# In two attention loops, the copies and scores of the pair after next are put ahead of the turned outputs of the current pair

## The chip, the core and the metric

The kernel runs on one core of one Trainium2 chip. The metric is the device time of one execution in microseconds (us). A run here is one timed execution; the profile is one more execution, with the hardware profiler on. The engines named below are TensorE (PE, with PEld for its weight loads), VectorE (DVE), ScalarE (ACT), GpSimd (POOL) and SyncE (SP), which only issues loads.

## What is computed

Two transformer-like blocks run one after the other on 256 tokens of width 2048, in float32. The change touches only the two attentions of the first block. Each has 8 heads and 256 keys.

```python
def differential_attention(q, k, v, lam, rel_bias):
    logits = jnp.einsum('bqhcd,bkhcd->bchqk', q_blk, k) * scale     # two maps (c) a head
    logits = logits + bias
    p = jax.nn.softmax(logits, axis=-1)
    a = p[:, 0] - lam32 * p[:, 1]
    return jnp.einsum('bhqk,bkhe->bqhe', a, v)      # then rms_norm over each head's 128 outputs

def latent_attention(q, k, v):                      # 192-wide q and k: 128 plus a rotated tail of 64
    logits = jnp.einsum('bqhd,bkhd->bhqk', q_blk, k) * scale
    p = jax.nn.softmax(logits, axis=-1)
    return jnp.einsum('bhqk,bkhd->bqhd', p, v)
```

The outputs of both attentions, side by side, are multiplied by `w_out`; feed-forward layers and the second block follow.

## The kernel before

Every engine has one program, written out by hand, which it runs from top to bottom. Semaphores join the programs. Each large matrix product is made of three products of split operands (`x_hi`, `x_lo` with `w_hi`, `w_lo`): ACT writes `w_hi` (L1139), DVE writes `w_lo` (L1743), PE multiplies (L547). Weights come in by SP through four `raw` slots. The input modulation (`w_ada`) is summed on DVE in pieces called folds (L1763); a fold frees its `raw` slot.

The attentions work by pairs of heads: pairs 0 to 3, and within a pair heads s=0 and s=1, which have their own PSUM banks and their own part of `staged`, `stT`, `lg` and `turned`. The loop over i has pair i as the current one; at the same time it works on pair i+1 ("ahead 2", counted in heads) and pair i+2 ("ahead 4"). The steps of one pair, in the order in which its data go:

1. DVE stages the normalized q and k (`stage_diff` L1956; `stage_mla` L2109 to L2114).
2. PE turns them (`turn_diff` L701; `turn_mla` L767, L769), that is, transposes them into PSUM.
3. ACT copies them to `stT` (`begin_diff` L1314, L1315; `begin_mla` L1395 to L1397) and raises `head_taken`. In this document these are **the copies**.
4. PE makes **the scores** (L714; L780, L781) and raises `head_scored`.
5. DVE takes the largest of each row (`scores_diff` L1971, L1972; `max_mla` L2099, with one fold ahead of each head) and raises `head_max`.
6. ACT makes the exponentials (L1325; L1403). In the differential attention DVE then mixes the two maps (`mix_diff` L1978 to L1986).
7. PE turns the weights (L676), ACT copies them (L1309), PE multiplies them by the values (L686).
8. The outputs are scaled: in the differential attention with squares on ACT (L1334), roots on POOL (L2788, L2789) and DVE (L1994); in the latent one on DVE (L2133).
9. PE turns the outputs (`turn_out`, L693): **the turned outputs**, signalled by `head_oT`.
10. ACT writes `x_hi` from them (`high_diff` L1341, L1342; `high_mla` L1414); DVE then writes `x_lo` (L1961 in `end_diff`, `end_mla`) and raises `head_done`, for which step 7 of the next pair waits on PE.

DVE's program, which the change leaves alone, has this order in each iteration of the differential attention, and nearly the same one in the latent one:

```python
            for i in range(HD // 2 - 1):
                if i < HD // 2 - 2:
                    for s in range(2):
                        stage_diff(i, s, 2)
                scores_diff(i, 2)
                scale_diff()
                work("a")
                mix_diff(2)
                end_diff(i)
```

Only two of the iterations, i=0 and i=1, have a pair after next; so only those hold what the change moves. SP waits for the last `head_done` before it loads the next folds' weights into `ring`, and POOL before it loads `x1`.

Of the kernel before, what the change touches and what calls it, by code (L numbers as in the profile page):

```python
# [43 lines left out]
HD = 8  # L44
# [122 lines left out]
def build(nc, t, out):  # L167

    ctx = ExitStack()
    with ctx:  # L170
# [45 lines left out]
        def col(name, k=0, n=1):  # L216
            at = ROWS[name][0] + k
            return cols[:, at:at + n]
# [267 lines left out]
        def _(pe):  # L486
# [210 lines left out]
            def turn_diff(ahead):  # L697
                for s in range(2):
                    pe.wait_ge(head_staged, pl.at("head", ahead + s + 1))
                    for j in range(4):  # L700
                        last = pe.transpose(psum[:, 4 * s, j * P:(j + 1) * P], staged[:, s, j, :], ident[:, :])  # L701
                    last.then_inc(head_turned, 1)

            def score_diff(ahead):
                for s in range(2):
                    pe.wait_ge(head_taken, pl.at("head", ahead + s + 1))
                    if ahead:
                        pe.wait_ge(head_max, pl.at("head", ahead + s - 1))
                    elif s == 1:
                        pe.wait_ge(ada_taken, pl.at("ada", 1))  # L710
                    for c in range(2):
                        half = slice(64 * c, 64 * c + 64)
                        for a in range(TT):
                            last = pe.matmul(psum[:, 4 * s + 1 + c, a * SEQ:(a + 1) * SEQ], stT[half, s, 0, a * P:(a + 1) * P],  # L714
                                             stT[half, s, 0, SEQ:2 * SEQ], start=True, stop=True)
                    last.then_inc(head_scored, 1)

            def weigh_diff(i):
                for s in range(2):
                    turn_weights(s, lg[:, s, 0, :], head_mixed, pl.at("head", s + 1))  # L720
                for s in range(2):
                    weigh(s, stT[:, s, 1, :], lambda kt: proj[:, kt, i * 256 + 2048 + s * P:i * 256 + 2048 + (s + 1) * P],
                          pl.at("head", s + 1), 4 * s + 3)

            def turn_out_diff():
                for s in range(2):
                    turn_out(s, staged[:, s, 4:6, :], pl.at("head", s + 1), 4 * s + 3)

            def first_latent():

                begin(c_hi, c_lo, 0, 2)
                multiply(C_Q[0])
# [9 lines left out]
            for i in range(HD // 2):  # L742
                weigh_diff(i)
                if i < HD // 2 - 2:
                    turn_diff(4)
                elif i == HD // 2 - 1:
                    first_latent()
                turn_out_diff()
                if i < HD // 2 - 2:
                    score_diff(4)  # L750
                pl.step("head", 2)
            pe.wait_ge(head_done, pl.at("head", 0))

# [9 lines left out]
            def turn_mla(ahead):  # L763
                for s in range(2):
                    pe.wait_ge(head_staged, pl.at("head", ahead + s + 1))
                    for j in range(4):
                        pe.transpose(psum[:, 4 * s, j * P:(j + 1) * P], staged[:, s, j, :], ident[:, :])  # L767
                    for j in range(4):
                        last = pe.transpose(psum[0:64, 4 * s + 3, j * P:(j + 1) * P],  # L769
                                            staged[:, s, 4 + j // 2, (j % 2) * 64:(j % 2) * 64 + 64], ident[:, :])  # L770
                    last.then_inc(head_turned, 1)

            def score_mla(ahead):
                for s in range(2):
                    pe.wait_ge(head_taken, pl.at("head", ahead + s + 1))
                    if ahead:
                        pe.wait_ge(head_exp, pl.at("head", ahead + s - 1))
                    for a in range(TT):
                        to = psum[:, 4 * s + 2, a * SEQ:(a + 1) * SEQ]
                        pe.matmul(to, stT[:, s, 0, a * P:(a + 1) * P], stT[:, s, 0, SEQ:2 * SEQ], start=True, stop=False)  # L780
                        last = pe.matmul(to, turned[0:64, s, a * P:(a + 1) * P], turned[0:64, s, SEQ:2 * SEQ], start=False, stop=True)  # L781
                    last.then_inc(head_scored, 1)

            def weigh_mla(i):
                for s in range(2):
                    turn_weights(s, lg[:, s, 0, :], head_exp, pl.at("head", s + 1))
                for s in range(2):
                    weigh(s, stT[:, s, 1, :], lambda kt: kvm[:, kt, i * 512 + s * 256 + P:i * 512 + (s + 1) * 256],
                          pl.at("head", s + 1), 4 * s + 1)

            def turn_out_mla():
                for s in range(2):
                    turn_out(s, scaled_mla[:, s, :, :], pl.at("head", s + 1), 4 * s + 1)

            def first_out():

                pe.wait_ge(head_exp, pl.at("head", 2))
                multiply(A8)
                begin(x_hi, x_lo, 0, 8)
                multiply("gg")  # L800
# [5 lines left out]
            for i in range(HD // 2):  # L806
                weigh_mla(i)
                if i < HD // 2 - 2:
                    turn_mla(4)
                elif i == HD // 2 - 1:  # L810
                    first_out()
                turn_out_mla()
                if i < HD // 2 - 2:
                    score_mla(4)
                pl.step("head", 2)
            multiply("gg")
            sum_ada()
# [303 lines left out]
        def _(act):  # L1121
# [189 lines left out]
            def begin_diff(ahead):  # L1311
                for s in range(2):
                    act.wait_ge(head_turned, pl.at("head", ahead + s + 1))
                    act.activation(stT[:, s, 0, 0:SEQ], psum[:, 4 * s, 0:SEQ], ACT.Identity, scale=col("g_q_diff"))  # L1314
                    act.activation(stT[:, s, 0, SEQ:2 * SEQ], psum[:, 4 * s, SEQ:2 * SEQ], ACT.Identity,  # L1315
                                   scale=col("g_k_diff")).then_inc(head_taken, 1)
# [21 lines left out]
            def high_diff(i):  # L1338
                for s in range(2):
                    act.wait_ge(head_oT, pl.at("head", s + 1))  # L1340
                    pl.link(act.activation(turned[:, s, 0:SEQ], psum[:, 4 * s + 3, 256:512], ACT.Identity, scale=comb[:, 2, 0:1]))  # L1341
                    act.activation(x_hi[:, i * 2 + s:i * 2 + s + 1, :], turned[:, s, 0:SEQ].unsqueeze(1), ACT.Copy).then_inc(head_high, 1)  # L1342
# [5 lines left out]
            for i in range(HD // 2 - 1):  # L1348
                square_out()
                weights_diff(2)  # L1350
                high_diff(i)
                if i < HD // 2 - 2:
                    begin_diff(4)
                pl.step("head", 2)
                pl.step("norm", 2)
            split(C_Q[0])
# [35 lines left out]
            def begin_mla(ahead):  # L1392
                for s in range(2):
                    act.wait_ge(head_turned, pl.at("head", ahead + s + 1))
                    act.activation(stT[:, s, 0, 0:SEQ], psum[:, 4 * s, 0:SEQ], ACT.Identity, scale=col("g_q_mla"))  # L1395
                    act.activation(stT[:, s, 0, SEQ:2 * SEQ], psum[:, 4 * s, SEQ:2 * SEQ], ACT.Identity, scale=col("g_k_mla"))
                    act.activation(turned[0:64, s, :], psum[0:64, 4 * s + 3, :], ACT.Copy).then_inc(head_taken, 1)  # L1397
# [9 lines left out]
            def take_weights_mla():  # L1407
                for s in range(2):
                    take_weights(s, stT[:, s, 1, :], pl.at("head", s + 1))

            def high_mla(i):
                for s in range(2):
                    act.wait_ge(head_oT, pl.at("head", s + 1))
                    act.activation(x_hi[:, i * 2 + 8 + s:i * 2 + 9 + s, :], psum[:, 4 * s + 1, 256:512].unsqueeze(1),  # L1414
                                   ACT.Copy).then_inc(head_high, 1)
# [4 lines left out]
            for i in range(HD // 2 - 1):  # L1420
                take_weights_mla()
                weights_mla(2)
                high_mla(i)
                if i < HD // 2 - 2:
                    begin_mla(4)
                pl.step("head", 2)
            split(A8 + S0)
            take_weights_mla()
# [1509 lines left out]
```

## Time and profile before

| | |
|---|---|
| median of 3 runs | 2298.05 us (2292.43 to 2299.0) |
| the profiled execution | 2293.86 us, of which the span is 2292.0 us |
| busy share of the span | PE 94%, DVE 68%, ACT 43%, POOL 7% |
| differential attention | 361 to 431 us of the span |
| latent attention | 464 to 536 us of the span |

Most of the span is L547, the large products. In the attentions the engines take turns on small pieces, and the time is set by the chain of waits rather than by one engine's work.

### The profile page before, as it was taken

The numbers are of one execution on the slowest core, as the hardware profiler recorded it, in microseconds if no ns is written. First come the engines' busy times: TensorE is split into PE (matmuls) and PEld (weight loads), VectorE is DVE, ScalarE is ACT, GpSimd is POOL, SyncE is SP. The second block draws the span as 40 slices with busy tenths as digits, with TensorE's granted clock in tenths as the row PEclk, the third lists the DMA queues.
The fourth block names the chain that finished last, engine by engine and source line by source line (L and its number), as shares of the span: only waits on it lengthen the run. The fifth ranks groups of instructions, "written<-read, shape, count | busy, mean of one in ns | idle before, by whom it ended". The sixth has DMA issues, their size and how long they took to land.

```text
span 2292.0 us, 26450 instructions
## 1 busy us (share of the span) xinstructions
PE 2143.8 (94%) x9742; PEld 1743.5 (76%) x9742; DVE 1551.2 (68%) x1697; ACT 995.2 (43%) x1274; POOL 160.2 (7%) x219
## 2 busy tenths in 40 slices
PE   3789997787989999999999999998999999999997
PEld 2578886556778888888888888887787878888886
DVE  5887987666877755555555556488778788865554
ACT  5235544532453344434444454533343444444443
POOL 2000003100000000000000005230202000000000
PEclk9999998888999999999999999999999999999999
DMA  9996992427978876557666566665454555557653
GB/s 333 400 357 209 385 334 92 138 74 274 332 236 277 280 229 188 190 189 216 189 189 191 186 207 214 179 180 174 140 157 154 184 176 174 191 185 239 187 190 138
DMA packets 223264, 490.21 MB, mean 214 GB/s; under 512 B 15322, under 2 KB 17728, under 8 KB 221872
## 3 DMA queue, kind: packets, MB, share of 16 engines
q1 hardware_dynamic: 218080, 467.20, 62.2%
q0 software_dynamic: 4112, 17.16, 2.2%
q10 hardware_dynamic: 960, 4.35, 0.5%
q8 instruction: 71, 1.16, 0.2%
q14 instruction: 41, 0.34, 0.0%
HBM read 482.35 MB, written 6.29 MB: 213 GB/s over the span
## 4 chain that ended last, share of the span: by engine, by line
PE 79%; DVE 9%; DMA 6%; ACT 3%; issue 2%; POOL 1%; ACTq 0%; SPq 0%; DVEq 0%; POOLq 0%
PE psum L547 72%; DMA ring<-in_w_ada 4%; DVE w_lo L1743 2%; DVE acc_b L1763 1%; DVE acc L1763 1%; DMA raw<-in_w_gate 1%; ACT w_hi L1139 1%; PE psum L686 1%; PE psum L877 1%; PE psum L504 1%; PE psum L917 1%; PE psum L781 1%; PE psum L780 1%; PE psum L714 1%; POOL head_stats L2757 0%
## 5 line engine op out<-in xcount | busy, mean ns | idle before, releaser
L1743 DVE TENSOR_TENSOR w_lo<-raw,w_hi 128x1024 fp32r<-128x1024 f32 x698 | 857.7, 1236 | 594.5 <-ACT w_hi L1139 584.3
L1139 ACT ACTIVATE w_hi<-raw 128x1024 fp32r<-128x1024 f32 (+1 forms) x698 | 734.7, 1056 | 1099.9 <-PE psum L547 881.4
L547 PE MATMUL psum<-w_hi,x_hi 128*128 128x512 f32 (+1 forms) x2048 | 816.0, 398 | 39.7 <-DVE w_lo L1743 37.2
L547 PE MATMUL psum<-w_hi,x_lo 128*128 128x512 f32 (+1 forms) x2048 | 800.8, 391 | 0.0
L547 PE MATMUL psum<-w_lo,x_hi 128*128 128x512 f32 (+1 forms) x2048 | 800.8, 391 | 0.0
L547 PEld LDWEIGHTS psum<-w_hi,x_hi 128*128 128x128 f32 x2048 | 388.2, 190 | 135.5 <-DVE w_lo L1743 37.7
L547 PEld LDWEIGHTS psum<-w_lo,x_hi 128*128 128x128 f32 x2048 | 388.0, 189 | 82.0
L547 PEld LDWEIGHTS psum<-w_hi,x_lo 128*128 128x128 f32 x2048 | 388.7, 190 | 77.8 <-issue 1.0
L547 PE MATMUL psum<-w_hi,f_hi 128*128 128x512 f32 x352 | 137.7, 391 | 0.0
L547 PE MATMUL psum<-w_lo,f_hi 128*128 128x512 f32 x352 | 137.1, 389 | 0.0
L547 PE MATMUL psum<-w_hi,f_lo 128*128 128x512 f32 x352 | 137.0, 389 | 0.0
L1763 DVE SCALAR_TENSOR_TENSOR acc<-ring,c_act,acc 128x1024 f32<-128x1024 f32 x75 | 96.2, 1282 | 12.6 <-DMA ring<-in_w_ada 9.5
L1763 DVE SCALAR_TENSOR_TENSOR acc_b<-ring,c_act,acc_b 128x1024 f32<-128x1024 f32 x60 | 76.9, 1281 | 14.9 <-DMA ring<-in_w_ada 13.8
L547 PEld LDWEIGHTS psum<-w_lo,f_hi 128*128 128x128 f32 x352 | 66.1, 188 | 13.7
L547 PEld LDWEIGHTS psum<-w_hi,f_lo 128*128 128x128 f32 x352 | 66.1, 188 | 13.6
L547 PEld LDWEIGHTS psum<-w_hi,f_hi 128*128 128x128 f32 x352 | 66.1, 188 | 13.5
L547 PE MATMUL psum<-w_hi,yo_hi 128*128 128x512 f32 x192 | 75.1, 391 | 0.0
L547 PE MATMUL psum<-w_hi,yo_lo 128*128 128x512 f32 x192 | 74.7, 389 | 0.0
L547 PE MATMUL psum<-w_lo,yo_hi 128*128 128x512 f32 x192 | 74.7, 389 | 0.0
L1763 DVE SCALAR_TENSOR_TENSOR acc<-raw,c_act,acc 128x1024 f32<-128x1024 f32 x45 | 57.8, 1284 | 3.6
L547 PE MATMUL psum<-w_hi,m_hi 128*128 128x512 f32 x128 | 50.0, 391 | 0.0
L547 PE MATMUL psum<-w_lo,m_hi 128*128 128x512 f32 x128 | 49.8, 389 | 0.0
(364 smaller groups left out, 1744.9 us busy)
## 6 DMA issues: line engine op xcount, KB each, us to landing
raw<-in_w_in SPq DMA_DIRECT2D x264, 512.0 KB, 4.2
ring<-in_w_ada SPq DMA_DIRECT2D x144, 512.0 KB, 6.1
raw<-in_w_gate SPq DMA_DIRECT2D x88, 512.0 KB, 3.9
raw<-in_w_up SPq DMA_DIRECT2D x88, 512.0 KB, 4.4
raw<-in_w_down SPq DMA_DIRECT2D x88, 512.0 KB, 4.0
raw<-in_w_out SPq DMA_DIRECT2D x64, 512.0 KB, 4.0
raw<-in_w_ada SPq DMA_DIRECT2D x48, 512.0 KB, 4.7
raw<-in_w_branch SPq DMA_DIRECT2D x48, 512.0 KB, 4.1
```

Source lines behind the costliest of these rows:

```text
L504: last = pe.transpose(psum[0:src.shape[1], bank, j * P:j * P + r], src, ident[0:r, 0:r])
L547: last = pe.matmul(pair(b)[:, a, 0:width], x[:, k, cut], w[:, s, kk, 0:width], start=(u == 0 and kk == 0 and n == 0), stop=(u == units - 1 ...
L686: last = pe.matmul(psum[:, bank, i * P:(i + 1) * P], wT[:, kt * SEQ + i * P:kt * SEQ + (i + 1) * P], value(kt), start=(kt == 0), stop=(kt ...
L714: last = pe.matmul(psum[:, 4 * s + 1 + c, a * SEQ:(a + 1) * SEQ], stT[half, s, 0, a * P:(a + 1) * P], stT[half, s, 0, SEQ:2 * SEQ], start= ...
L780: pe.matmul(to, stT[:, s, 0, a * P:(a + 1) * P], stT[:, s, 0, SEQ:2 * SEQ], start=True, stop=False)
L781: last = pe.matmul(to, turned[0:64, s, a * P:(a + 1) * P], turned[0:64, s, SEQ:2 * SEQ], start=False, stop=True)
L877: last = pe.transpose(to[:, j * P:(j + 1) * P], src, ident[:, :])
L917: last = pe.matmul(psum[:, 6 + j, ri * SEQ:(ri + 1) * SEQ], bT[rows, ri, f, :], uT[rows, f, :], start=True, stop=True)
L1139: act.activation(w_hi[:, s, :, 0:width], raw[:, r, :, 0:width], ACT.Copy).then_inc(hi_ready, 1)
L1743: dve.tensor_tensor(w_lo[:, s, :, 0:width], raw[:, r, :, 0:width], w_hi[:, s, :, 0:width].bitcast(F32), ALU.subtract).then_inc(raw_used, 1)
L1763: last = dve.scalar_tensor_tensor(to, src, c, to, ALU.mult, ALU.add)
```

## The change

The edit moves two calls on PE and two on ACT. Nothing is added or removed, and the waits inside the moved calls are the same.

```diff
@@ PE, differential attention @@
                 weigh_diff(i)
                 if i < HD // 2 - 2:
                     turn_diff(4)
+                    score_diff(4)
                 elif i == HD // 2 - 1:
                     first_latent()
                 turn_out_diff()
-                if i < HD // 2 - 2:
-                    score_diff(4)
                 pl.step("head", 2)
@@ PE, latent attention @@
                 weigh_mla(i)
                 if i < HD // 2 - 2:
                     turn_mla(4)
+                    score_mla(4)
                 elif i == HD // 2 - 1:
                     first_out()
                 turn_out_mla()
-                if i < HD // 2 - 2:
-                    score_mla(4)
                 pl.step("head", 2)
@@ ACT, differential attention @@
                 square_out()
                 weights_diff(2)
-                high_diff(i)
                 if i < HD // 2 - 2:
                     begin_diff(4)
+                high_diff(i)
@@ ACT, latent attention @@
                 take_weights_mla()
                 weights_mla(2)
-                high_mla(i)
                 if i < HD // 2 - 2:
                     begin_mla(4)
+                high_mla(i)
```

On PE, in the differential attention, iterations i=0 and i=1 read like this before (L676 turns the weights, L686 multiplies them by the values, L701 turns q and k of the pair after next, L693 turns the outputs, L714 is the scores):

```order
L676 MATMUL psum<-ident,lg 128x128 x8
L686 MATMUL psum<-proj,stT 128x128 x8
L701 MATMUL psum<-ident,staged 128x128 x8
L693 MATMUL psum<-ident,staged 128x128 x4
L714 MATMUL psum<-stT 128x256 x8
```

In the changed kernel the same place reads:

```order
L676 MATMUL psum<-ident,lg 128x128 x8
L686 MATMUL psum<-proj,stT 128x128 x8
L701 MATMUL psum<-ident,staged 128x128 x8
L714 MATMUL psum<-stT 128x256 x8
L693 MATMUL psum<-ident,staged 128x128 x4
```

So the eight score matmuls now stand ahead of the four that turn the outputs. On ACT, in the same iterations, before (L1325 the exponentials of the next pair, L1341 and L1342 `x_hi` of the current one, L1314 and L1315 the copies of the pair after next, L1309 the copies of the turned weights):

```order
L1325 ACTIVATE lg,small<-lg,small 128x256 x8
L1341 ACTIVATE turned<-psum,comb 128x256
L1342 ACTIVATE x_hi<-turned 128x256
L1341 ACTIVATE turned<-psum,comb 128x256
L1342 ACTIVATE x_hi<-turned 128x256
L1314 ACTIVATE stT<-psum,cols 128x256
L1315 ACTIVATE stT<-psum,cols 128x256
L1314 ACTIVATE stT<-psum,cols 128x256
L1315 ACTIVATE stT<-psum,cols 128x256
L1309 ACTIVATE stT<-psum 128x512 x2
```

And in the changed kernel, where every line number is two lower:

```order
L1323 ACTIVATE lg,small<-lg,small 128x256 x8
L1312 ACTIVATE stT<-psum,cols 128x256
L1313 ACTIVATE stT<-psum,cols 128x256
L1312 ACTIVATE stT<-psum,cols 128x256
L1313 ACTIVATE stT<-psum,cols 128x256
L1339 ACTIVATE turned<-psum,comb 128x256
L1340 ACTIVATE x_hi<-turned 128x256
L1339 ACTIVATE turned<-psum,comb 128x256
L1340 ACTIVATE x_hi<-turned 128x256
L1307 ACTIVATE stT<-psum 128x512 x2
```

The copies stay behind the exponentials of the next pair; they pass only the four instructions that write `x_hi`. The latent attention has the same exchange. DVE's, POOL's and SP's orders are the same as before.

## Rows read from the trace of the kernel before

**Rows 1.** The page: its span and the chain that ended last, by line
```profile
span 2292.0 us, 26450 instructions
...
PE psum L547 72%; DMA ring<-in_w_ada 4%; DVE w_lo L1743 2%; DVE acc_b L1763 1%; DVE acc L1763 1%; DMA raw<-in_w_gate 1%; ACT w_hi L1139 1%; PE psum L686 1%; PE psum L877 1%; PE psum L504 1%; PE psum L917 1%; PE psum L781 1%; PE psum L780 1%; PE psum L714 1%; POOL head_stats L2757 0%
```

**Rows 2.** Chain that ended last, differential attention, i=0: start us, us, what
```profile
382.21 3.93 ACT lg L1325 x16
386.14 0.37 ACT turned L1341
...
387.76 0.36 ACT stT L1314
...
388.54 3.95 PE psum L714 x16
...
393.39 0.60 ACT stT L1309
```

**Rows 3.** Timeline of DVE, differential attention: start us, us, [idle before <-releaser]
```profile
389.74 1.43 DVE L1956 TENSOR_TENSOR staged<-proj,head_stats 128x256 f32<-128x256 f32 x4
393.47 1.23 DVE L1971 SCALAR_TENSOR_TENSOR lg<-psum,bias_t 128x1024 f32<-128x1024 f32 x1 [2.30 <-PE psum L676]
...
397.12 1.22 DVE L1972 TENSOR_REDUCE small<-lg 128x4 f32<-128x1024 f32 x1
```

**Rows 4.** Chain, differential attention, i=1 and the mixing of the last pair
```profile
400.68 0.37 ACT turned L1341
...
403.08 3.85 PE psum L714 x16
...
407.62 1.24 DVE lg L1971
...
417.67 0.89 DVE lg L1986 x2
```

**Rows 5.** Chain, latent attention, i=0
```profile
490.40 0.44 PE psum L769 x4
490.83 0.23 PE psum L693 x2
491.09 0.66 ACT x_hi L1414 x2
491.75 0.36 ACT stT L1395
...
492.98 0.70 PE psum L780 x2
...
499.02 1.15 PE psum L781 x2
```

**Rows 6.** Timeline of DVE, latent attention
```profile
491.57 0.76 DVE L1961 TENSOR_TENSOR x_lo<-psum,x_hi 128x256 fp32r<-128x256 f32 x2 [1.57 <-ACT x_hi L1414]
492.25 0.42 DVE L2109 TENSOR_TENSOR staged<-proj,head_stats 128x256 f32<-128x256 f32 x1
...
494.39 1.28 DVE L1763 SCALAR_TENSOR_TENSOR acc<-raw,c_act,acc 128x1024 f32<-128x1024 f32 x1
...
500.20 0.69 DVE L2099 TENSOR_REDUCE small<-psum 128x2 f32<-128x512 f32 x1 [2.51 <-PE psum L781]
```

**Rows 7.** Chain, latent attention, i=1 and i=2
```profile
509.64 0.70 PE psum L780 x2
...
514.73 0.60 PE psum L676 x4
...
518.36 0.35 DVE lg L2133
```

**Rows 8.** Windows of the latent attention: us, busy (x) of PE, PEld, DVE, ACT, POOL, PEclk, DMA share, GB/s
```profile
489.00:495.00 6.00, 4.29 (x28) 3.05 (x27) 4.27 (x15) 3.04 (x8) 0.00 (x0) 1.00 0.00 0
495.00:505.00 10.00, 10.00 (x32) 6.83 (x33) 4.13 (x8) 3.02 (x10) 0.00 (x0) 0.52 0.35 105
```

**Rows 9.** Timeline of SP at the end of the latent attention
```profile
535.58 16.41 SPq L396 DMA_DIRECT2D ring<-in_w_ada  x8
```

## The prediction, made before the changed kernel ran

> **What bounds the kernel now.** I read the page first, then the chain that ended last, then the timelines of the engines in the two attentions, and the windows for the clock. The page shows a span of 2292.0 us, of which L547, the large products, has 72% of the chain [rows 1]. The change cannot touch that part. The attentions last some 70 us each, and there the chain passes from engine to engine. In iteration i=0 of the differential attention it reads: the exponentials on ACT for 3.93 us, the four `x_hi` instructions of the current pair from 386.14, the copies of the pair after next from 387.76, the scores on PE from 388.54 for 3.95 us, and the copies of the turned weights at 393.39 [rows 2]. In the latent attention it reads: q and k turned, outputs turned at 490.83, `x_hi` at 491.09, copies at 491.75, scores from 492.98 [rows 5]. So both moved steps are on the chain, and each stands behind work of another pair. That is what one would like to remove. But what is put behind has users too: `x_lo` on DVE needs `x_hi`, `x_hi` now needs outputs that PE turns only after the scores, and on DVE the staging and the maxima of the next iteration stand behind `x_lo`. The question is whether DVE has slack for that.
>
> **What passes on.** At the end of the latent attention SP waits for the last `head_done` before it loads `ring`; its eight loads start at 535.58 [rows 9]. What the attentions gain or lose moves these loads by as much, so I pass it on to the end in full.
>
> **Differential attention, i=0.** Before, `x_hi` takes 387.76 - 386.14 = 1.62 us, and from copies to scores it is 388.54 - 387.76 = 0.78 us [rows 2]. After the change the copies start at 386.14, the scores at 386.92, and they end 3.95 us later at 390.87. Only then does PE turn the outputs. The trace of before has 0.26 us from that to `x_hi` (490.83 to 491.09 [rows 5]), so `x_hi` starts at 391.13 and ends at 392.75. ACT then copies the turned weights, at 392.75 where it was 393.39 [rows 2]: the 1.62 us are not gained, only 0.64 of them, since `x_hi` is on the chain again, behind the scores.
>
> DVE pays for it. Its second `x_lo` (0.43 us, by half of a pair's 0.76 and a start-up [rows 6]) ends at 393.2. Staging starts there, where it started at 389.74, and takes 1.43 us, to 394.6. The scores of the next pair, which before DVE took up at 393.47 after a wait of 2.30 us, are taken up at 394.6 [rows 3]. So the wait of 2.30 us was the cover, 3.45 us are laid upon it, and 1.15 us stick out. The first head's maximum needs two instructions (1.23 + 1.22 us [rows 3]) and is ready at 397.1, the second's at 397.12 + 1.22 + 1.15 = 399.5. The exponentials started at 400.68 - 3.93 = 396.75 [rows 2, 4]. Now the first head's start at 397.1, the second's at 399.5, and 3.93 / 2 = 1.96 us later, at 401.5, both are done: 0.8 us later than 400.68 [rows 4]. The gain of 0.64 us has become a loss of 0.8 us.
>
> **Differential attention, i=1.** Copies at 401.5, scores at 402.3 (before 403.08), their end 3.85 us later at 406.1 [rows 4]. Then 0.26 us, 1.62 us and 0.43 us until `x_lo` is done: 408.4. There is no staging in this iteration. DVE takes up the next scores at 408.4, before at 407.62 [rows 4], so 0.8 us later. From there to the last mixing, which begins at 417.67 [rows 4], DVE is all but never idle, and what it does keeps its order. The last pair's weights are late by that 0.8 us, and with them the end of this attention. With the hand-overs that I left out (0.02 to 0.05 us each) I take **+1.0 us** for the differential attention.
>
> **Latent attention, i=0.** Before, the second head's q and k are turned at 490.83; the first head's were done 2 x 0.44 us sooner [rows 5]. The copies of the first head no longer wait for outputs and `x_hi`: they start at about 490.0, before at 491.75 (-1.75), and the scores at 491.2. The scores last from 492.98 to 499.02 + 1.15 = 500.17, 7.19 us [rows 5], so they end at 498.4. `x_hi` starts at 498.7 and `x_lo` 0.48 us behind it (491.57 - 491.09 [rows 5, 6]), to end 0.76 us later at 499.9. Staging, which before started at 492.25 [rows 6], starts at 499.85: 7.6 us later. The cover is DVE's wait of 2.51 us ahead of the second maximum at 500.20 [rows 6]; without that wait the maximum would have started at 497.7. Now it starts at 505.3 and is ready 0.9 us later. The second head's exponentials (3.93 us for sixteen pieces [rows 2], here four: 0.98 us, less a little) end at 507.1.
>
> **Latent attention, i=1 and i=2.** The copies start at 507.1. Before, they started at 509.64 - 1.23 = 508.4 [rows 5, 7], so 1.3 us are still gained. Scores from 508.35, for 514.73 - 509.64 = 5.09 us [rows 7], to 513.4. `x_hi` at 513.7, `x_lo` from 514.15 to 514.9. Only behind it come two folds and two maxima; by [rows 6] these take 497.7 - 494.39 + 0.9 = 4.2 us back to back, to 519.1. Before, the folds of this iteration ran while PE still made the scores. The outputs of pair 2 are scaled behind the maxima, with four instructions of some 0.27 us, and that ends at 520.2; before, the last of them started at 518.36 and ended at 518.71 [rows 7]. That is 1.5 us later, and the weights, outputs and products behind it come in the order that they had: **+1.5 us**.
>
> **Sum.** +1.0 + 1.5 = +2.5 us by these steps, and with some ten more hand-overs left out in the latent attention I take +3. The profiled execution's own time is 2293.86 us, 2292.0 of span and 1.86 around it; 2293.9 + 3 = 2296.9. That execution is 4.2 us under the median of the three runs shown, 2298.05. The middle of the four executions is 2295.95, and with +3 I forecast 2299 us.
>
> **The one price that can move.** TensorE's granted clock differs within a loop. It is 1.00 from 489 to 495 and 0.52, nearly all at the lower level, 1.2 GHz, from 495 to 505 [rows 8]; the first two score matmuls of i=0 take 0.70 us and the last two 1.15 [rows 5]. Had all of i=0's run at the upper level, they would take 5.09 us [rows 7], 2.1 less; had i=1's run like i=0's, 2.1 more. Both are bounds for this term. Ahead of i=0's scores PE sits idle for 1.9 us now (490.83 + 0.23 to 492.98 [rows 5]), and will for some 0.4 (490.83 to 491.2). Ahead of i=1's it will wait for the late exponentials. The Trainium skill, TensorE: Matmul & The Clock Gate, Part 1: The HAM clock gate, says that the clock is halved after TensorE has been idle and given back once it has been busy; by that rule less idle time ahead of i=0's scores is a gain. By the same rule the wait ahead of i=1's can be a loss. I leave the clock as it was and keep both ends.
>
> **The rivals.** *A gain of what was moved.* If DVE covers everything, each iteration keeps its step: 2 x 1.62 + 2 x 1.75 = 6.7 us, 2289 us. For it speaks that copies and scores are on the chain in all four iterations; against it, that `x_lo` is ahead of staging and maxima on DVE, with covers of 2.30 and 2.51 us for delays of 3.45 and 7.6.
>
> *The clock stays up.* The latent attention's i=0 scores at 2.4 GHz: -2.1, so +0.9 us in all, 2297 us.
>
> *Slower by more than noise: the clock falls in three places.* Longer waits of PE turn i=1's latent scores to 1.2 GHz (+2.1), and the turned weights and the products with the values in both attentions, which the score ratio of 7.19 to 5.09 prices at some 1.5 us an iteration for four iterations, of which perhaps three are on the chain (+4.5). That is +3 + 6.6 = +9.6, 2305.5 us. It decides once it takes 4 us more than my sum.
>
> *It does nothing.* The two moves cancel, or waits for loads behind 535.58 take the difference up: +0, 2296 us.
>
> **How the numbers follow.** About what a measurement of this kernel can tell from no change is 0.3%, or 6.9 us. DVE's late `x_lo` as worked out, +1 to +6: 0.66. Clock up: 0.11. Nothing: 0.07. Gain of what was moved: 0.07, of which two thirds reach beyond 6.9 us with the spread of the runs. Clock down: 0.09, mostly beyond 6.9. So faster 0.05, same 0.86, slower 0.09. The range takes in the clock's bounds on either side (+3 - 2.1 and +3 + 2.1) and the spread of the median (2292.4 to 2299.0 over three runs, or some 3 us either way), and reaches toward both outer rivals: 2293 to 2306.
>
> **What would show it.** In the changed trace, in i=0 and i=1 of each attention: scores start right after the copies, 1.6 us earlier in the differential i=0 and 1.75 in the latent i=0; ACT idles from the copies' end until PE has turned the outputs, some 3.5 us in the differential attention; DVE waits for `x_hi` (L1340 and L1412 by the new numbering) for some 3 us ahead of its `x_lo`, and for 7 in the latent attention; the wait for PE ahead of L1969 and of the second L2097 is gone; exponentials of the second head wait for their maximum. The forecast is wrong if DVE's wait for scores is still there, or if the granted clock differs by more than one stretch of a few us.

## The result and the profile after

| | before | changed |
|---|---|---|
| median | 2292.20 us (2287.38 to 2299.0, 20 runs) | 2300.16 us (2296.32 to 2303.46, 20 runs) |
| profiled span | 2292.0 us | 2299.1 us |

The ratio of the changed kernel to the kernel before is 1.0032, with a 95% interval of 1.0024 to 1.0040. Of 2292 us that is +7.3 us, between +5.5 and +9.2. The median before fell to 2292.2 us once there were 20 runs of it. Below, a ratio is turned into us in the same way.

The page of the changed kernel has the same 26450 instructions; what moved is the chain ([rows 1] before):

```profile
span 2299.1 us, 26450 instructions
...
PE psum L547 70%; DMA ring<-in_w_ada 4%; DVE w_lo L1741 3%; DVE acc L1761 2%; DVE acc_b L1761 1%; ACT w_hi L1137 1%; DMA raw<-in_w_gate 1%; PE psum L875 1%; DMA raw<-in_w_out 1%; PE psum L504 1%; PE psum L915 1%; PE psum L779 1%; PE psum L780 1%; PE psum L686 1%; POOL head_stats L2755 0%
```

The chain of the changed kernel in the differential attention, i=0 and the start of i=1 (start us, us, what):

```profile
385.44 0.36 ACT stT L1312
...
386.21 3.11 PE psum L714 x16
389.32 0.63 PE psum L693 x2
...
389.98 0.48 ACT turned L1339
...
392.09 1.42 DVE staged L1954 x4
393.51 1.15 DVE lg L1969
...
397.06 1.23 DVE small L1970
...
398.32 2.08 ACT lg L1323 x8
...
401.16 3.55 PE psum L714 x16
...
417.26 0.89 DVE lg L1984 x2
```

The reader is to see the order that was forecast: copies, scores, turned outputs, `x_hi`, then DVE's staging, which started at 389.74 before and starts at 392.09. The second head's exponentials are started by DVE's maximum. But the last mixing starts at 417.26, where it was 417.67 [rows 4]. This execution is 0.3 us ahead as it enters the loop and 0.7 us ahead at the exponentials in front of the moved steps (381.52 against 382.21 [rows 2]); the products with the values between the two took 0.4 us less. So the differential attention as a whole cost nothing in this trace, and the moved steps by themselves some 0.3 us.

The latent attention, DVE's timeline and then PE's first score instructions of i=0 and i=1:

```profile
498.50 0.76 DVE L1959 TENSOR_TENSOR x_lo<-psum,x_hi 128x256 fp32r<-128x256 f32 x2 [7.33 <-ACT x_hi L1412]
...
504.52 0.68 DVE L2097 TENSOR_REDUCE small<-psum 128x2 f32<-128x512 f32 x1
```

```profile
492.52 0.70 PE L779 MATMUL psum<-stT 128*128 128x256 f32 x2 [0.53 <-ACT turned L1395]
...
507.70 1.22 PE L779 MATMUL psum<-stT 128*128 128x256 f32 x2 [4.58 <-ACT turned L1395]
```

DVE waits 7.33 us for `x_hi`, and the last maximum no longer waits for scores ([rows 6]: 2.51 us). PE then waits 4.58 us ahead of i=1's scores. The chain goes on:

```profile
507.70 1.22 PE psum L779 x2
...
515.83 1.15 PE psum L780 x2
516.98 0.63 PE psum L693 x2
...
522.89 1.04 DVE lg L2131 x4
...
544.86 1.69 PE psum L576 x16
```

And the windows of the four sets of score matmuls (the eighth column is the granted clock):

```profile
386.20:389.30 3.10, 3.08 (x17) 2.30 (x17) 2.56 (x8) 0.68 (x2) 0.00 (x0) 0.65 0.45 160
401.10:404.70 3.60, 3.54 (x17) 2.87 (x18) 3.11 (x10) 0.73 (x3) 0.00 (x0) 0.57 0.51 146
492.50:497.60 5.10, 5.08 (x17) 2.43 (x17) 0.00 (x0) 1.17 (x3) 0.00 (x0) 1.00 0.00 0
507.70:517.00 9.30, 9.29 (x17) 4.09 (x18) 0.00 (x0) 1.15 (x3) 0.00 (x0) 0.50 0.04 17
```

In one respect i=0 gained: before, half of its scores ran at the lower level (7.19 us [rows 5], clock 0.67 in the window from 493.0 to 500.2), and here all of them ran at 2.4 GHz, in 5.1 us. i=1's scores start 1.9 us sooner than before (509.64 [rows 7]) but take 9.28 us at 1.2 GHz instead of 5.09 at 2.4, so they end at 516.98 instead of 514.73. The scaling of pair 2 starts at 522.89 and ends at 523.93, before at 518.71 [rows 7]. Before, the sum over `ones` (L576) that follows the attention started at 540.03:

```profile
540.03 1.69 PE psum L576 x16
```

Here it is at 544.86, 4.8 us later. Not all of that comes from the moved steps. Pair 1's scores, which stand ahead of them, ran partly at 2.4 GHz before and wholly at 1.2 GHz here. The first two of them, before and after:

```profile
476.35 0.67 PE L780 MATMUL psum<-stT 128*128 128x256 f32 x2 [2.72 <-ACT lg L1403]
```

```profile
476.07 1.19 PE L779 MATMUL psum<-stT 128*128 128x256 f32 x2 [2.72 <-ACT lg L1401]
```

The turning of pair 2's q and k, the last step ahead of what was moved, starts at 489.09 before and at 490.25 here:

```profile
489.09 0.44 PE psum L767 x4
```

```profile
490.25 0.44 PE psum L766 x4
```

So a lead of 0.3 us (476.07 against 476.35) had become a lag of 1.2 us before the first moved step of this attention. From there to the end of pair 2's scaling it is 29.6 us before and 33.7 us here: the moved steps cost 4.1 us in this trace. The other 2.3 us of the profiled difference of 7.1 come behind the sum over `ones`; ACT waits there for loads in both traces, but which wait makes the difference was not traced.

### The profile page after: what moved, and what is told of

Same layout as the page of the kernel before. It is cut to its first block, busy times and chain, and to the rows that moved or that the text cites. A ratio compares the mean times of both kernels' runs of the same rounds, so it can differ in the third digit from the quotient of the medians.

```text
span 2299.1 us, 26450 instructions
## 1 busy us (share of the span) xinstructions
PE 2143.3 (93%) x9742; PEld 1741.0 (76%) x9742; DVE 1550.1 (67%) x1697; ACT 996.0 (43%) x1274; POOL 160.4 (7%) x219
## 4 chain that ended last, share of the span: by engine, by line
PE 76%; DVE 11%; DMA 6%; ACT 3%; issue 2%; POOL 1%; ACTq 0%; DVEq 0%; SPq 0%; POOLq 0%
PE psum L547 70%; DMA ring<-in_w_ada 4%; DVE w_lo L1741 3%; DVE acc L1761 2%; DVE acc_b L1761 1%; ACT w_hi L1137 1%; DMA raw<-in_w_gate 1%; PE psum L875 1%; DMA raw<-in_w_out 1%; PE psum L504 1%; PE psum L915 1%; PE psum L779 1%; PE psum L780 1%; PE psum L686 1%; POOL head_stats L2755 0%
```

## The experiments

All are edits of the kernel before or of the changed one. Each was timed against the kernel before on the same chip, but not all on one chip. The ratios:

| kernel | ratio (95% interval) | us |
|---|---|---|
| diff_only | 1.0001 (0.9987 to 1.0014) | +0.2 |
| latent_only | 1.0026 (1.0015 to 1.0038) | +6.0 |
| latent_i0 | 1.0014 (1.0003 to 1.0025) | +3.2 |
| latent_i1 | 0.9993 (0.9980 to 1.0006) | -1.6 |
| end_late | 1.0001 (0.9991 to 1.0011) | +0.2 |
| filled | 1.0027 (1.0016 to 1.0039) | +6.2 |
| filled_short | 1.0022 (1.0013 to 1.0032) | +5.0 |
| copies_only | 0.9958 (0.9942 to 0.9973) | -9.6 |
| copies_diff | 1.0004 (0.9993 to 1.0014) | +0.9 |
| copies_latent | 0.9982 (0.9969 to 0.9995) | -4.1 |
| copies_late_latent | 0.9972 (0.9962 to 0.9983) | -6.4 |
| copies_end_late | 0.9992 (0.9980 to 1.0004) | -1.8 |

The medians of the same runs can differ from these by up to 3 us: latent_i0 has 2297.13 against 2291.13, or +6.0. The intervals are what is to be read, more than their middles.

**Which attention: diff_only, latent_only.** The change's four calls are moved in one attention only.

> Only the differential attention gets the change. Theory A (the loss sits in the latent attention, where x_lo comes late on DVE and PE, kept waiting 4.58 us, makes the last scores at the lower clock): no difference from before, -1 to +1.5 us. Rival B (the loss is spread over both attentions, by the late x_lo as forecast, +1.0 here): +1 to +3 us. Rival C (the times differ because loads land otherwise in the stages behind the attentions, whatever is moved): several us, as with the whole change.

> Only the latent attention gets the change. Theory A: nearly the whole loss, +5 to +8 us, and in its trace i=1's scores take 9 us where they took 5.1. Rival B: +1.5 to +3 us, with those scores at 5 us. Rival C: as with the whole change, but with no late stretch inside the attention.

The differential part makes no difference; the latent part makes +6.0 of the +7.3 us, and the two add up within their intervals. In latent_only's chain the lower clock is there too:

```profile
505.48 1.22 PE psum L780 x2
...
513.61 1.15 PE psum L781 x2
```

Theory A holds for the place, rival B's even spread does not. Rival C fails as put, since diff_only shows no loss over its runs; but single executions do differ by several us behind the attentions (last section).

**Which iteration: latent_i0, latent_i1.** The kernel before, with the exchange for one i:

```diff
                     turn_mla(4)
+                    if i == 0:
+                        score_mla(4)
                 elif i == HD // 2 - 1:
                     first_out()
                 turn_out_mla()
-                if i < HD // 2 - 2:
+                if i < HD // 2 - 2 and i != 0:
                     score_mla(4)
```

and the same on ACT with `begin_mla(4)` ahead of `high_mla(i)`.

> The change in the latent attention's i=0 alone. Theory A: i=0's late x_lo holds up staging and maxima of i=1, whose exponentials, and so whose x_hi, copies and scores, are late; i=1 then has no gain of its own, as outputs and x_hi stand ahead of its copies: +3 to +7 us. The rival, that both iterations lose alike: +2.5 to +3.5.

> The change in the latent attention's i=1 alone. No staging follows, only two folds and two maxima, and the copies gain 1.8 us. Theory A: -1 to +2 us. The rival, that both iterations lose alike: +2.5 to +3.5.

i=0 alone costs 3.2 us, i=1 alone costs nothing that can be told. The intervals overlap a little, from 1.0003 to 1.0006, so they part the two only just. Together they make +1.6, where latent_only has +6.0; the middles do not add up, and the intervals (some 2.5 to 3 us each) are wide enough to hide that. The trace of latent_i0 shows the mechanism: PE waits for turned outputs' scaling, which is behind the late maxima on DVE, and then for the copies, and the scores are slow.

```profile
501.43 0.95 PE L693 MATMUL psum<-ident,lg 128*128 128x128 f32 x4 [2.85 <-DVE lg L2137]
504.05 1.22 PE L780 MATMUL psum<-stT 128*128 128x256 f32 x2 [1.67 <-ACT turned L1399]
```

**Is it `x_lo`'s place on DVE: end_late.** The changed kernel, with `x_lo` of pair i put into the next iteration:

```diff
     def scores_diff(i, ahead, late=False):
         for s in range(2):
+            if late and s == 1:
+                end_diff(i - 1, 2)
...
     max_mla(2)
+    if i > 0:
+        end_mla(i - 1, 2)
     scale_mla()
     sums_mla(2)
-    end_mla(i)
+    if i == HD // 2 - 2:
+        end_mla(i)
```

The second argument takes two heads off the count that is waited for; the differential loop drops its own `end_diff(i)` in the same way.

> The changed kernel, and on DVE x_lo of pair i no longer stands ahead of the next iteration's staging and maxima: in the differential attention it goes between the two heads' maxima, in the latent one behind both. Theory A: the latent attention's exponentials no longer wait for x_lo, PE's wait of 4.58 us falls to some 2 us, and the time is at or under before's, -3 to +2 us. A rival by which the loss comes from PE's order alone (turned weights behind scores and turned outputs): it stays at +5 to +8 us.

The loss is gone: 1.0001. PE's and ACT's orders are those of the changed kernel, so their order alone, without the late `x_lo` ahead of staging and maxima, is not what costs. In its trace PE waits 0.53 us ahead of i=1's scores instead of 4.58, and DVE waits for scores again, not for `x_hi`:

```profile
504.85 0.70 PE L779 MATMUL psum<-stT 128*128 128x256 f32 x2 [0.53 <-ACT turned L1395]
```

```profile
498.86 0.69 DVE L2101 TENSOR_REDUCE small<-psum 128x2 f32<-128x512 f32 x1 [0.42 <-PE psum L780]
...
499.66 0.75 DVE L1959 TENSOR_TENSOR x_lo<-psum,x_hi 128x256 fp32r<-128x256 f32 x2
```

The edit has a price in the differential attention, where the products with the values now wait for `x_lo`, in i=0 and i=1 alike:

```profile
393.43 2.02 PE L686 MATMUL psum<-proj,stT 128*128 128x128 f32 x16 [2.63 <-DVE x_lo L1959]
```

So 1.0001 is what is left of a gain in the latent attention and a loss in the differential one. `x_lo` late in the latent attention alone, on the changed kernel, was not run.

**How much is the clock: filled, filled_short.** The changed kernel with idle matmuls ahead of i=1's scores, 36 and 18 of them:

```diff
+    def keep_busy(n):
+        for _ in range(n):
+            pe.matmul(psum[64:P, 3, 0:P], ones[:, 64:P], ones[:, :], start=True, stop=True)
...
                     turn_mla(4)
+                    if i == 1:
+                        keep_busy(18)
                     score_mla(4)
```

> The changed kernel, with 36 idle matmuls (128x128 by 64 columns wide weights, ones times ones, into a part of PSUM that nobody reads) on PE in the latent attention's i=1, where PE waits 4.58 us ahead of the scores. They change no operand and no order, and last some 4 us at the upper clock. Theory A splits in two here. If the lower clock of the scores is the larger part (9.28 us against 5.09), the scores take 5 to 6 us and the time falls by 3 to 4 us against the changed kernel: +3 to +5 over before. If the late x_lo alone sets the time, the scores get faster and nothing else moves by more than 1 us: it stays at +6 to +8.

> As the kernel with 36 idle matmuls, but 18. The 36 ran as 72 instructions for 8.07 us, 3.5 us more than PE's wait of 4.58, so that price hid what the clock gave. 18 take some 4.0 us at the upper clock and fit. If the lower clock is a part of the loss: scores of i=1 in 5.1 us, and 2 to 4.5 us less than the changed kernel, +3 to +5 over before. If not: +6 to +8.

The 36 were mis-sized: each is two instructions, and they ran for 8.07 us, past the end of the wait. The 18 fit. PE's timeline in filled_short:

```profile
500.31 4.14 PE L803 MATMUL psum<-ones 128*64 128x128 f32 x36
504.97 0.70 PE L779 MATMUL psum<-stT 128*128 128x256 f32 x2 [0.52 <-ACT turned L1401]
...
509.99 0.66 PE L693 MATMUL psum<-ident,lg 128*128 128x128 f32 x4
```

In this execution the scores take 5.1 us, so filling the wait kept the clock up: 4.2 us less than in the changed kernel's trace for the same scores. Over the runs the gain is smaller, +5.0 where the changed kernel has +7.3; the intervals overlap (1.0013 to 1.0032 against 1.0024 to 1.0040), and the two were not timed side by side. All fourteen traces point the same way: i=1's scores ran wholly at 1.2 GHz in the three in which PE stood idle longest ahead of them without filling (4.58 us, 4.59 us, and 2.85 and 1.67 us in latent_i0), and wholly at 2.4 GHz in the other eleven, where that wait was at most 1.72 us or was filled. That the clock is a part of the loss is likely by this; how large a part of the loss over the runs is open.

**The copies alone: copies_only, copies_diff, copies_latent.** The kernel before, with only ACT's two calls exchanged. PE still turns the outputs ahead of the scores.

```diff
-                high_mla(i)
                 if i < HD // 2 - 2:
                     begin_mla(4)
+                high_mla(i)
```

> In both attentions ACT makes the copies ahead of x_hi, as in the changed kernel, but PE turns the outputs ahead of the scores, as before. x_hi is then late by the copies alone (1.5 us in the differential, 2.4 in the latent attention) and not by the scores. Theory A, and its part that the scores between turn_mla and turn_out are what makes x_hi and x_lo late: faster than before, by 3 us in each attention by the same working, -3 to -7 us in all. A rival by which the early copies themselves harm (ACT's order): slower than before, +1 to +5 us.

> Copies early on ACT, in the differential attention alone, PE's order as before. By the steps of the working, the scores start 1.6 us sooner in both iterations and x_lo is late by 1.5 us, within DVE's wait of 2.30: -3 to -4 us. If the measured -9.7 us of the two attentions together lies mostly here, -5 to -7.

> Copies early on ACT in the latent attention alone, PE's order as before. The differential part alone made no difference that could be told (ratio 1.0004), and both parts together gave 0.9958. If the gain sits in the latent attention, -6 to -10 us here. If the two parts do not add up, because what the differential one gains is given back or not according to where the clock falls in the latent one, -2 to -5 us.

copies_only is 9.6 us faster than before (6.2 to 13.3 us), more than the 3 to 7 that were expected, and some 17 us faster than the changed kernel by the two ratios, from half of the same edit. So it is PE's exchange that costs, as long as DVE keeps its order. In copies_only `x_hi` waits for the copies only, and DVE's wait ahead of `x_lo` in the latent i=0 is 2.87 us where the changed kernel has 7.33:

```profile
487.89 0.76 DVE L1961 TENSOR_TENSOR x_lo<-psum,x_hi 128x256 fp32r<-128x256 f32 x2 [2.87 <-ACT x_hi L1414]
```

The parts alone give +0.9 and -4.1, together -3.2, which with their intervals (some 2.5 and 3 us) meets the edge of copies_only's. copies_only has 6 runs against their 12. Its size is therefore not settled, its sign is. copies_diff was expected at -3 to -4 us. Its trace does leave the differential attention 3.2 us early (the last mixing at 414.45, before 417.67), but half of that is gone before the latent attention's i=0: all of pair 1's scores ran at 1.2 GHz, where before the first ones ran at 2.4, and the scores of i=0 start at 491.40, 1.6 us early.

```profile
473.33 1.19 PE L780 MATMUL psum<-stT 128*128 128x256 f32 x2 [2.72 <-ACT lg L1403]
```

Its profiled span is 1.5 us shorter than before's. Whether the rest is lost in the other executions or is under their spread is open.

**Both together: copies_late_latent, copies_end_late.** copies_only with `x_lo` behind the maxima, in the latent attention alone and in both.

> Copies early in both attentions, PE's order as before, and in the latent attention alone x_lo goes behind the maxima of the next iteration. In the trace of copies_only, i=1's exponentials still wait for a chain from x_lo through staging, folds and maxima (487.9 to 494.8 us), and x_lo behind the maxima takes it off. So 1 to 4 us less than copies_only, -11 to -14 us against before. If the products with the values then wait for x_lo as long as was gained, it is the same as copies_only.

> Copies early on ACT with PE's old order (the fastest so far, -9.7 us), and DVE's x_lo behind the maxima as in end_late. If x_lo ahead of staging still costs something with the early copies, it is 0.5 to 3 us faster than copies_only; if DVE's waits of 2.3 and 2.5 us cover it there, it is the same, or up to 2 us slower, since the products with the values wait for x_lo.

Neither beats copies_only. copies_late_latent was expected at -11 to -14 us and has -6.4; its interval overlaps that of copies_only, so the two can't be told apart. In both, the products with the values now wait for `x_lo` in the latent attention, by 0.38 us in each iteration; that is little, since in copies_only they wait 0.25 us there for ACT's copies of the weights.

```profile
492.32 2.02 PE L686 MATMUL psum<-proj,stT 128*128 128x128 f32 x16 [0.38 <-DVE x_lo L1961]
```

copies_end_late, expected within a few us of copies_only, is 7.8 us slower by the two ratios. Its trace shows a large wait in the differential attention, as in end_late: 2.43 us in i=0 and 2.22 us in i=1, where copies_only has 0.25 and none.

```profile
392.67 3.18 PE L686 MATMUL psum<-proj,stT 128*128 128x128 f32 x16 [2.43 <-DVE x_lo L1961]
```

One comparison more speaks for `x_lo` as the cause. With DVE's old order PE's exchange costs 17 us (changed kernel against copies_only); with `x_lo` late it costs 2 us (end_late against copies_end_late), within the intervals of the two.

## Why the prediction was right in direction and small in size

The forecast of 2299 us, with a range of 2293 to 2306, held the median of 2300.16. The difference did not come out as forecast: +7.3 us and not +3. It lies at the edge of the 0.3%, with its middle just beyond; I gave 0.86 to stay within and 0.09 to pass on the slow side. That the absolute time fits so well is luck: I set before at 2295.95, and it is 2292.2. From the right base the same steps give 2295.2, 5 us below the median, though the range, moved down with it to 2289 to 2302, would still have held it.

**The mechanism** was the forecast's: `x_hi` behind the scores, `x_lo` late on DVE, staging and maxima behind it, the second head's exponentials waiting for their maximum. The rows forecast for that are in the trace after: DVE's wait of 7.33 us ("for 7 in the latent attention"), its waits for scores gone; only in the differential attention is DVE's wait for `x_hi` 2.06 us where some 3 were forecast. Staging in the latent i=0 was forecast 7.6 us later; it starts 8.9 us behind the turning of q and k (499.18 less 490.25) where it was 3.2 (492.25 [rows 6] less 489.09), so 5.8 us later, and i=0's scores were 2.1 us shorter than the forecast had them. end_late shows that it is the cause, since moving `x_lo` on DVE alone takes the loss away. The rival of a gain from what was moved fell with latent_only. That two moves cancel holds for the differential attention only.

One of the two signs of being wrong did come: the granted clock differs in more than one stretch. It rose for the scores of the latent i=0 (0.67 to 1.00) and for those of the differential i=0 (0.50 to 0.65), and it fell for the scores of the latent i=1 (1.00 to 0.50) and for pair 1's ahead of them. The order of waits was forecast, the clock was not.

**The differential term** was +1.0 and measured nothing (diff_only 1.0001); but that interval, some 3 us either way, does not exclude +1.0. In the trace of the changed kernel the moved steps cost 0.3 us. The steps hold but the scores took 3.11 and 3.55 us instead of 3.95 and 3.85 [rows 2, 4], 1.1 us less, with a clock of 0.65 and 0.57 in place of one nearly all at the lower level. With the scores as long as before it would have been +1.4.

**The latent term** was +1.5 and measured +6.0. The step that failed is "I leave the clock as it was and keep both ends". i=1's copies were forecast 1.3 us sooner and the scores did start 1.9 us sooner; but PE's wait ahead of them, 1.7 us before, became 4.58, and in both traces, of the changed kernel and of latent_only, all of these scores ran at 1.2 GHz. The end that I kept was too near: +2.1 us, from 7.19 less 5.09, where the 7.19 were themselves partly at the upper level. The last two matmuls took 1.15 us [rows 5], and eight such pairs are 9.2 us, so 4.1 us more than 5.09. With that bound the sum of +3 would have reached +7.1.

In the trace of the changed kernel the two stretches of clock account for most of what the term missed. Counted from the turning of pair 2's q and k, the moved steps cost 4.1 us. The forecast's +1.5, less 2.1 for i=0's scores at the upper level and with 4.2 for i=1's at the lower, is +3.6, so the steps without the clock were right to 0.5 us. What is between these 4.1 us of one execution and the +6.0 over latent_only's runs stays open. The rule of the Trainium skill's page TensorE: Matmul & The Clock Gate (Part 1: The HAM clock gate), that idle time halves the clock and busy time gives it back, named the loss for i=1, and these traces agree: 0.50 in the window of those scores, and the upper level with the same wait filled in filled_short. They do not show the drop right behind each wait: before, the clock fell in the middle of i=0's scores, at 495.5, when PE had been busy with them for 2.5 us after a wait of 1.71.

**What passes on** is a second step that failed: "I pass it on to the end in full". In these two traces SP's eight loads start at 535.58 [rows 9] and at 540.39, 4.8 us later, and the span is 7.1 us longer; in other traces more is added or lost behind that point (last section).

## What to carry to other kernels

Before a step is moved ahead of another, ask what the overtaken one's users have queued behind it: here `x_lo` stood ahead of the next iteration's staging and maxima, staging began 5.8 us later than before, counted from the same turning of q and k, and DVE had 2.5 us of cover. Move each engine's part of such an edit by itself where that can run: ACT's half gave 9.6 us and PE's half took them back and 7 more. PE's half alone can't run here: its scores would wait for copies behind `x_hi`, and `x_hi` for outputs that PE turns behind the scores. When a wait on TensorE grows, price the work behind it wholly at the lower clock as well.

## What the runs showed that was not expected

The clock differs between profiled executions in code that is the same; whether the execution or the chip makes the difference was not tested. In diff_only the latent attention is that of before, yet its two sets of scores start 12.31 us apart, where before it was 16.66:

```profile
493.14 0.70 PE L779 MATMUL psum<-stT 128*128 128x256 f32 x2 [1.72 <-ACT turned L1396]
...
505.45 0.70 PE L779 MATMUL psum<-stT 128*128 128x256 f32 x2 [1.71 <-ACT turned L1396]
```

```profile
495.00:505.00 10.00, 8.49 (x55) 6.33 (x54) 6.09 (x15) 4.35 (x15) 0.00 (x0) 1.00 0.31 105
```

The clock was 1.00 from 495 to 505, before 0.52 [rows 8]. That execution led by 4.2 us there and by 5.3 us when SP's eight loads began, and still had a span of 2291.8 us, 0.2 less than before. So a lead or a lag in the attentions does not pass to the end as it stands. SP's eight loads and the span, each less the value before (535.58 and 2292.0):

| trace | loads | span | behind the loads |
|---|---|---|---|
| changed kernel | +4.8 | +7.1 | +2.3 |
| latent_only | +2.8 | +5.5 | +2.7 |
| latent_i0 | -1.6 | +3.6 | +5.2 |
| diff_only | -5.3 | -0.2 | +5.1 |
| copies_only | -12.3 | -11.8 | +0.5 |
| copies_latent | -9.2 | -9.3 | -0.1 |

Behind the loads, in stages that no edit touched, these and the other traces differ from before by -0.1 to +5.2 us. Why is open. So one trace against another does not price an edit of a few us in such a loop: differences of 4 us come and go, and only many runs tell.
